# Two-layer decoder trunk on 8 cores: down weights gathered in float32, the remaining casts and the zeros moved out of the feed-forward

## The chip, the cores and the metric

The kernel runs on the 8 cores of one Trainium2 chip, each core on one sequence of the batch; the cores share no data. The metric is the device time of one execution, in microseconds, of the slowest core. Engines are TensorE (PE in the rows; PEld is its weight load), VectorE (DVE), ScalarE (ACT), GpSimd (POOL) and SyncE (SP). Here POOL computes almost nothing: it issues DMAs (those that cast from float32 to bfloat16, and the indirect ones) in program order, and waits in that order. SP issues the plain DMAs, in its own order. Both feed the same 16 DMA engines of the core.

## The reference

```python
def reference(x, positions, ...):                    # x (8, 2048, 1024) float32
    for l in range(2):
        xn = rmsnorm(x, attn_norm[l])
        x = x + token_mixer(xn, ...)                 # convolution branch and latent attention, gated, then w_o
        hn = rmsnorm(x, ffn_norm[l])
        if l == 0: x = x + (silu(hn @ w_gate) * (hn @ w_up)) @ w_down          # 1024 -> 2816 -> 1024
        else:      x = x + moe_swiglu(hn, router, w_gate_e, w_up_e, w_down_e)  # top 2 of 8, 1024 -> 1408 -> 1024
    return rmsnorm(x, final_norm)
```

## The kernel before

All weights arrive in float32 and are multiplied in bfloat16; most are cast by the DMA that loads them. The residual stream stays in SBUF (`XRES`, float32), everything else shares one buffer, `ARENA`, so most transfers read `ARENA` in the rows. Each layer runs in stages:

- **Mixer** (`pe_mixer`): projections and attention, woven together; four tiles of 512 queries (t = 0 to 3). The projections of tile t + 1 run inside the attention of tile t. For each tile SP loads two rope tables (`tables`, from `TABD`), stores the normed input to DRAM (`XND`) and copies the rotated key rows of one head to the other seven (SBUF to SBUF, 32 partitions, 224 KB: the key copy, L1784).
- **Convolution and gates** (`pe_conv`, `pe_gates`): SP loads the normed input again, tile by tile (stages "C" and "G", L1800). The first of these loads is issued once the last key projection is done, long before attention ends. POOL loads the convolution's weights (`pool_mixer`, L1556) when the projections are done, and those of the gates (`pool_gates`, L1560 to L1563) when attention ends; `w_o` (L1565) follows when the convolution is over.
- **Feed-forward, layer 0** (`pe_ffn`, `pool_ffn`): 22 chunks of 128 hidden columns, in groups of 6, 5, 6 and 5. A chunk is 64 matmuls (gate and up, 4 token tiles); after the last chunk of a group the group's down product runs, 32 matmuls per chunk. Gate and up weights have three buffers (chunk n waits for the end of chunk n - 3), down weights six (so chunk n also waits for the down product of the group of chunk n - 6).
- **Experts, layer 1** (`pe_route`, `pe_moe`): tokens are sorted into blocks by expert: the normed rows are scattered into a DRAM buffer, `XG`, which must hold zeros elsewhere. There are 8 big blocks of 512 rows and 7 small ones of 256, alternating. For each block POOL gathers tokens, gate and up weights (three parts) and down weights by indirect DMAs, with an index per row computed on the chip; a small block with the expert of the big one before it has indices out of bounds, and nothing is moved. TensorE runs up(b), then transposes the tokens of block b + 1, then down(b).

The expert weights are not gathered from the inputs but from bfloat16 copies in DRAM, `WGUB` (gate and up) and `WDB` (down), which the kernel makes itself by 128 casting DMAs from DRAM to DRAM: 88 for gate and up, 512 KB of result each, then 40 for down, of 512 or 768 KB. `pool_casts(pool, count)` issues the next `count` of them; each waits for the one two before it, so two are in flight, and POOL stands still meanwhile. They are spread: 30 at the start of layer 0's mixer, 24 ahead of chunk 2 of the feed-forward, 3 after every chunk from the third on, the rest at the start of layer 1's mixer. The zeros of `XG` (33 MB, `FILL` = 33 DMAs of 1 MB from a small zero tile `ZB`, also two in flight) are written by SP during the feed-forward.

Of the kernel before, what the change touches and what calls it, by code (L numbers as in the profile page):

```python
# [43 lines left out]
for _i in range(BIGS):  # L44
# [11 lines left out]
CASTS = [("gu", e, f, 1) for e in range(NE) for f in range(NF)] + [  # L56
    ("d", e, f, 3 if f == 8 else 2) for e in range(NE) for f in (0, 2, 4, 6, 8)]
FILL = XG_ROWS // 512
AWAY = 65536

# [157 lines left out]
def build_nc():  # L218
# [22 lines left out]
    wd_e = din("wd_e", [NE * DFE, D])  # L241
# [3 lines left out]
    WDB = nc.dram_tensor("WDB", [NE * 128, NF * D], BF16).ap()  # L245
# [6 lines left out]
    with contextlib.ExitStack() as es:  # L252
# [4 lines left out]
        ZB = es.enter_context(nc.sbuf_tensor("ZB", [128, 256], BF16))  # L257
# [66 lines left out]
        Q_T1, Q_T2 = (CF32[:, 2, :], CF32[:, 0, :]), (CF32[:, 3, :], CF32[:, 1, :])  # L324
        K_T1, K_T2 = (KT[96:128, n, 0:1024].bitcast(F32) for n in range(2))
# [181 lines left out]
        dr_in = [signal(f"dr_in{z}", SLOT_USERS[z], 16) for z in range(2)]  # L507
# [352 lines left out]
        def pe_moe(pe):  # L860
# [32 lines left out]
            def down(b):  # L893
                z = SLOT[b]
                pe.wait_ge(dr_in[z].sem, dr_in[z][b])
# [673 lines left out]
        def pool_casts(pool, count):  # L1569

            for i in range(casts_done[0], min(casts_done[0] + count, len(CASTS))):
                what, e, f, n = CASTS[i]
                row = (e * NF + f) * 128
                if what == "gu":
                    col = GU_PART[GU_OF[f]].index(f) * 2 * D
                    src, dst = wgu_e[row:row + 128, :], WGUB[GU_OF[f]][e * 128:(e + 1) * 128, col:col + 2 * D]
                else:
                    src = wd_e[row:row + n * 128, :].rearrange("(f p) d -> p f d", p=128)
                    dst = WDB[e * 128:(e + 1) * 128, f * D:(f + n) * D].rearrange("p (f d) -> p f d", f=n)
# [5 lines left out]
        def pool_ffn(pool):  # L1585
            group_of = [g for g, *_ in ffn_chunks()]
            for n, (g, size, cc, f, e) in enumerate(ffn_chunks()):
                col = e * DFE + f * 128
                if n == 2:
                    pool_casts(pool, 24)  # L1590
                    pool.wait_ge(wo_ps.sem, wo_ps[0, NT - 1, KC - 1])
# [11 lines left out]
                if n >= 3:  # L1603
                    pool_casts(pool, 3)
# [16 lines left out]
        def pool_moe(pool):  # L1621
# [25 lines left out]
            def down(b, before):  # L1647
# [3 lines left out]
                weights(DR[z], WDB, WIDX[:, b:b + 1]).then_inc(dr_in[z].sem, 16)  # L1651
# [69 lines left out]
        def _(dve):  # L1721
            dve.memset(ONESB[:], 1.0).then_inc(ones_set.sem, 1)
            dve.memset(ZB[:], 0.0).then_inc(z_set.sem, 1)
# [12 lines left out]
        def _(pool):  # L1736
            pool.dma_start(out=CB[:], in_=cb_d[:]).then_inc(cb_in.sem, 16)
            pool_w1(pool, 0)
            for l in LAYERS:
# [5 lines left out]
                pool_casts(pool, 30 if l == 0 else len(CASTS))  # L1745
                pool_mixer(pool, l)
# [8 lines left out]
        def _(sp):  # L1755
# [17 lines left out]
            for l in LAYERS:  # L1773
# [27 lines left out]
                if l == 0:  # L1801
                    sp.wait_ge(z_set.sem, z_set[0])
                    sp.wait_ge(hid.sem, hid[0, 0])
                    for n in range(FILL):
                        if n >= 2:
                            sp.wait_ge(z_done[n % 2].sem, z_done[n % 2][n - 2])
# [122 lines left out]
```

## Time and profile before

| | us |
|---|---|
| runs | 3036.8, 2957.9, 2970.7 (median 2970.7) |
| profiled execution | 2951.6; span of its slowest core (3) 2950.1 |

The stretches of core 3 in the profiled execution:

| stretch, us | stage | PE busy, us | granted clock | DMA share |
|---|---|---|---|---|
| 0 to 363 | layer 0: mixer | 267.9 | 0.91 | 0.66 |
| 363 to 689 | layer 0: convolution, gates | 318.9 | 1.00 | 0.64 |
| 701 to 1307 | layer 0: feed-forward | 471.0 | 0.89 | 0.93 |
| 1307 to 1639 | layer 1: mixer | 259.8 | 0.91 | 0.39 |
| 1639 to 1952 | layer 1: convolution, gates | 304.7 | 1.00 | 0.23 |
| 1952 to 2142 | layer 1: routing | 115.4 | 0.58 | 0.26 |
| 2142 to 2840 | layer 1: experts | 680.9 | 1.00 | 0.43 |
| 2840 to 2950 | output | 6.3 | 0.54 | 0.81 |

The granted clock is a share of TensorE's full 2.4 GHz. The DMA share is the mean busy share of the core's 16 DMA engines; since packets of several queues overlap it can pass 1. The other cores' spans are 2897.7 to 2945.3 us.

### The profile page before, as it was taken

To read this page: it belongs to the slowest core of one execution; us is meant where nothing else is said; L and a number is where in the kernel's file an instruction comes from. 1 tells how busy PE (TensorE), PEld (TensorE's weight loads), DVE (VectorE), ACT (ScalarE), POOL (GpSimd) and SP (SyncE) were. 2 spreads that over 40 slices of the span, in tenths; PEclk is the share of its full clock that TensorE was granted. 3 is DMA by queue.
4 is the path that set the end of the run, shared out by engine and by line. 5 is a ranking of instruction groups with operands and counts; after the bars stand their busy time and mean duration, and the time that the engine had idled before them with its cause. 6 is when DMAs were issued, how large, how long until landed. Compare 5 with 4: busy or idle time off the path is not lost.

```text
span 2950.1 us, 36286 instructions; the slowest of 8 cores (2897.7 to 2950.1 us)
## 1 busy us (share of the span) xinstructions
PE 2434.4 (83%) x11908; PEld 1189.5 (40%) x11908; DVE 1081.0 (37%) x1726; ACT 868.5 (29%) x1605; POOL 325.9 (11%) x395
## 2 busy tenths in 40 slices
PE   4778899999576988687788999987499999999950
PEld 1333344444232333232333444456345555555520
DVE  6654064453131313157650553332422222222236
ACT  2577812322000010023678311133222112111112
POOL 1000001001101111101000000002321111111022
PEclk8899999999788999897999999975599999999985
DMA  8895069908999994938202620002284453344158
GB/s 194 134 119 82 7 138 132 118 9 150 156 225 159 156 126 45 120 51 123 59 33 44 129 72 15 1 32 102 109 289 152 170 182 106 131 151 159 58 187 305
DMA packets 208658, 348.61 MB, mean 118 GB/s; under 512 B 60896, under 2 KB 139104, under 8 KB 201312
## 3 DMA queue, kind: packets, MB, share of 16 engines
q0 software_dynamic: 113232, 221.65, 41.6%
q1 hardware_dynamic: 95248, 124.64, 14.5%
q8 instruction: 105, 1.72, 0.2%
q14 instruction: 73, 0.60, 0.1%
HBM read 427.60 MB, written 161.74 MB: 200 GB/s over the span
## 4 chain that ended last, share of the span: by engine, by line
PE 67%; DMA 16%; issue 5%; ACT 5%; DVE 4%; POOL 1%; another core or an unknown queue 1%; ACTq 0%; SPq 0%; DVEq 0%; POOLq 0%
PE PS L626 56%; DMA WGUB<-wgu_e 7%; PE PS L703 4%; PE PS L687 3%; DMA WDB<-wd_e 3%; DMA ARENA<-w_up 2%; DMA out<-ARENA 2%; ACT ARENA L937 2%; PE PS L602 1%; DMA ARENA<-w_ukv 1%; DVE ARENA L1162 1%; ACT ARENA L945 1%; PE PS L815 1%; ACT ARENA L1021 1%
## 5 line engine op out<-in xcount | busy, mean ns | idle before, releaser
L626 PE MATMUL PS<-ARENA 128*128 128x512 bf16 (+2 forms) x8272 | 1748.2, 370 | 209.5 <-DMA ARENA<-w_up 133.8
L626 PEld LDWEIGHTS PS<-ARENA 128*128 128x128 bf16 (+1 forms) x8272 | 808.9, 99 | 1098.8 <-issue 324.1
L937 ACT ACTIVATE ARENA<-PS 128x512 bf16<-128x512 f32 (+3 forms) x640 | 302.6, 531 | 72.9 <-PE PS L690 31.6
L703 PE MATMUL PS<-ARENA 128*128 128x512 bf16 (+3 forms) x640 | 234.7, 367 | 85.2 <-ACT ARENA L937 83.9
L1031 ACT ACTIVATE ARENA<-PS 128x512 f32<-128x512 f32 (+1 forms) x165 | 82.1, 498 | 530.1 <-PE PS L626 517.1
L687 PE MATMUL PS<-ARENA 96*128 96x512 bf16 (+3 forms) x640 | 230.7, 369 | 4.7 <-DVE ARENA L1130 4.1
L626 PE MATMUL PS<-XRES,ARENA 128*128 128x512 bf16 x1012 | 222.4, 381 | 3.6 <-DVE ARENA L1521 3.6
L1511 DVE TENSOR_TENSOR ARENA<-ARENA,PS 128x512 bf16<-128x512 f32 (+1 forms) x165 | 92.9, 563 | 352.2 <-PE PS L626 340.6
L1472 DVE TENSOR_TENSOR ARENA<-ARENA,PS 128x512 bf16<-128x512 f32 x88 | 60.5, 687 | 402.1 <-PE PS L626 397.6
L988 ACT ACTIVATE ARENA<-PS 128x512 f32<-128x512 f32 x88 | 52.5, 597 | 523.0 <-PE PS L626 522.9
L973 ACT ACTIVATE ARENA<-PS 128x512 f32<-128x512 f32 x128 | 75.9, 597 | 308.1 <-PE PS L626 306.2
L1215 DVE TENSOR_TENSOR ARENA<-ARENA,PS 128x512 f32<-128x512 f32 x128 | 87.7, 687 | 189.8 <-PE PS L626 177.3
L703 PEld LDWEIGHTS PS<-ARENA 128*128 128x128 bf16 x640 | 64.3, 100 | 218.6 <-issue 195.7
L626 PEld LDWEIGHTS PS<-XRES,ARENA 128*128 128x128 bf16 x1012 | 98.9, 98 | 121.3 <-issue 6.0
L1521 DVE COPY ARENA<-PS 128x512 f32<-128x512 f32 x92 | 63.5, 691 | 199.4 <-PE PS L626 189.3
L570 ACT ACTIVATE ARENA<-XRES 128x512 bf16<-128x512 f32 x128 | 76.0, 624 | 137.5 <-PE PS L602 105.8
L1089 DVE SCALAR_TENSOR_TENSOR ARENA<-XRES,VECS,ARENA 128x512 bf16<-128x512 f32 x128 | 87.5, 746 | 77.7 <-ACT ARENA L594 77.6
L1169 DVE TENSOR_TENSOR ARENA<-PS,ARENA 64x512 bf16<-64x512 f32 x64 | 44.1, 689 | 192.5 <-ACT ARENA L947 191.3
L1481 DVE TENSOR_TENSOR XRES<-XRES,PS 128x512 f32<-128x512 f32 x128 | 87.9, 687 | 63.1 <-PE PS L626 63.1
L1582 POOL DMA_DIRECT2D WGUB<-wgu_e x88 | 46.1, 526 | 563.1 <-DMA WGUB<-wgu_e 473.2
L602 PE MATMUL PS<-ARENA,ONESB 128*128 128x512 bf16 x168 | 70.2, 443 | 36.1 <-ACT ARENA L570 31.6
L687 PEld LDWEIGHTS PS<-ARENA 96*128 96x128 bf16 x640 | 64.5, 101 | 50.9 <-issue 21.0
(130 smaller groups left out, 1483.8 us busy)
## 6 DMA issues: line engine op xcount, KB each, us to landing
WGUB<-wgu_e POOLq DMA_DIRECT2D x88, 512.0 KB, 10.6
XG<-ZB SPq DMA_DIRECT2D x33, 1024.0 KB, 24.4
YD<-ARENA SPq DMA_DIRECT2D x46, 512.0 KB, 2.8
ARENA<-XND SPq DMA_DIRECT2D x16, 1024.0 KB, 7.8
WDB<-wd_e POOLq DMA_DIRECT2D x32, 512.0 KB, 11.8
XRES<-xT SPq DMA_DIRECT2D x4, 2048.0 KB, 12.9
XND<-ARENA SPq DMA_DIRECT2D x8, 1024.0 KB, 8.5
ARENA<-w_in POOLq DMA_DIRECT2D x4, 2048.0 KB, 28.6
```

What stands on the lines that cost most here:

```text
L570: act.activation(out=SQ_OF.get(st, SQ)[no % 2], in_=stat_src(g, i), func=AF.Square).then_inc(squared.sem, 1)
L602: pe.matmul(PS[7][:], lhsT=ONESB[:], rhs=SQ_OF.get(g[1], SQ)[SQ_NO[g, i] % 2], start=i == 0, stop=i == n - 1, skip_group_check=True).then_ ...
L626: last = pe.matmul(out, lhsT=lhsT, rhs=rhs, start=i == 0, stop=i == n - 1, skip_group_check=True)
L687: mm = pe.matmul(bank[:, c0:TT], lhsT=KT[0:96, h, kc * 128:(kc + 1) * 128], rhs=QT[0:96, (8 * t + h) % Q_SLOTS, c0:TT], start=True, stop=k ...
L703: pe.matmul(PS[3 + h % 2][:, c0:TT], lhsT=V[:, kc, h // 2, 64 * (h % 2):64 * (h % 2) + 128], rhs=PT[n % 4][:, c0:TT], start=kc == 0, stop= ...
L937: act.activation(out=PT[n % 4][:, c0:TT], in_=PS[n % 3][:, c0:TT], func=AF.Exp, scale=SCALE).then_inc(prob.sem, 1)
L973: act.activation(out=G_SG[i], in_=PS[3 * (j % 2) + i][:], func=AF.Sigmoid).then_inc(gate_sig.sem, 1)
L1031: act.activation(out=M_SG[no % 2][:, 0:w], in_=PS[2 * (no % 2)][:, 0:w], func=AF.Silu).then_inc(m_silu.sem, 1)
L1089: dve.scalar_tensor_tensor(out=out, in0=XRES[:, k, tsl(t)], scalar=vcol(col), in1=RS_OF.get(st, RS_A), op0=ALU.mult, op1=ALU.mult).then_in ...
L1215: dve.tensor_tensor(out=G_SG[i], in0=G_SG[i], in1=PS[bank][:], op=ALU.mult).then_inc(gate_mul.sem, 1)
L1481: dve.tensor_tensor(out=XRES[:, j, tsl(t)], in0=XRES[:, j, tsl(t)], in1=PS[4 + no % 2][:], op=ALU.add).then_inc(ffn_res.sem, 1)
L1511: dve.tensor_tensor(out=HMID[:, f, 0:w], in0=M_SG[no % 2][:, 0:w], in1=PS[2 * (no % 2) + 1][:, 0:w], op=ALU.mult).then_inc(m_hid.sem, 1)
```

## The change

Three things.

1. `WDB` and its 40 casts go. The host lays the down weights out in six arrays `wd_e0` to `wd_e5` (one per two chunks of 128 rows, the last one), still float32, and the gather of a block's down weights is now six indirect DMAs that read float32 and cast on the way into SBUF, each with its own semaphore. TensorE waits for all six.
2. The 88 casts of gate and up are placed otherwise: 30 as before, 16 after the convolution's weight loads of layer 0, 40 ahead of chunk 2 of the feed-forward (24 before), none between the chunks, 2 at the start of layer 1's mixer.
3. The zeros of `XG` are written in layer 1's mixer: 4, 8 and 21 of the 33 DMAs behind the key copies of tiles 1, 2 and 3 on SP. Their source is no longer a 128-partition tile of its own with runs of 512 bytes but 32 unused partitions of the key buffer, with runs of 2 KB, set by POOL. In layer 1 POOL waits for all of them before it loads the gates' weights, which lie over the key buffer.

```diff
-CASTS = [("gu", e, f, 1) for e in range(NE) for f in range(NF)] + [
-    ("d", e, f, 3 if f == 8 else 2) for e in range(NE) for f in (0, 2, 4, 6, 8)]
+DN_PART = [[f, f + 1] if f + 1 < NF else [f] for f in range(0, NF, 2)]
+CASTS = [(e, f) for e in range(NE) for f in range(NF)]
+FILL_AT = (0, 0, 4, 12, FILL)
...
+        ZB = KT[96:128, 2, 0:D]
...
             def down(b):
                 z = SLOT[b]
-                pe.wait_ge(dr_in[z].sem, dr_in[z][b])
+                for q in range(len(DN_PART)):
+                    pe.wait_ge(dr_in[z][q].sem, dr_in[z][q][b])
...
         def pool_gates(pool, l):
             pool.wait_ge(pv.sem, pv[l, len(ITEMS) - 1])
+            if l == 1:
+                for i in range(2):
+                    pool.wait_ge(z_done[i].sem, z_done[i][max(z_done[i].at)])
...
                 if n == 2:
-                    pool_casts(pool, 24)
+                    pool_casts(pool, 40)
...
-                if n >= 3:
-                    pool_casts(pool, 3)
...
-                weights(DR[z], WDB, WIDX[:, b:b + 1]).then_inc(dr_in[z].sem, 16)
+                for q, fs in enumerate(DN_PART):
+                    weights(DR[z][:, fs[0] * D:(fs[-1] + 1) * D], wd_e[q], WIDX[:, b:b + 1]).then_inc(dr_in[z][q].sem, 16)
...
-                pool_casts(pool, 30 if l == 0 else len(CASTS))
+                    pool_casts(pool, 30)
+                else:
+                    pool.wait_ge(v_ones.sem, v_ones[l])
+                    pool.memset(ZB, 0.0).then_inc(z_set.sem, 1)
+                    pool_casts(pool, len(CASTS))
                 pool_mixer(pool, l)
+                if l == 0:
+                    pool_casts(pool, 16)
                 pool_gates(pool, l)
...
+            def fill(n0, n1):
+
+                for n in range(n0, n1):
+                    if n == 0:
+                        sp.wait_ge(z_set.sem, z_set[0])
+                    if n >= 2:
+                        sp.wait_ge(z_done[n % 2].sem, z_done[n % 2][n - 2])
+                    sp.dma_start(out=XG[n * 512:(n + 1) * 512, :].rearrange("(p a) d -> p a d", p=32),
+                                 in_=ZB.unsqueeze(1).to_broadcast([32, 16, D])).then_inc(z_done[n % 2].sem, 16)
...
+                    if l == 1:
+                        fill(FILL_AT[t], FILL_AT[t + 1])
```

Three places show the moves. A row is a line of code, the operation, and out<-in with its shape; "x3" is three in a row.

POOL in the feed-forward, before, from chunk 3 (its gate, up and down weights, then layer 1's first weights) to chunk 5:

```order
L1594 DMA ARENA<-w_gate 128x8x128
L1595 DMA ARENA<-w_up 128x8x128
L1600 DMA ARENA<-w_down 128x1024
L1547 DMA ARENA<-w_in 128x8x640
L1548 DMA ARENA<-wkr 128x8x64
L1549 DMA ARENA<-w_ukv 128x2x1024
L1550 DMA ARENA<-w_uq 128x3x1024
L1582 DMA WGUB<-wgu_e 128x2048 x3
L1594 DMA ARENA<-w_gate 128x8x128
L1595 DMA ARENA<-w_up 128x8x128
L1600 DMA ARENA<-w_down 128x1024
L1582 DMA WGUB<-wgu_e 128x2048 x3
```

The same place in the changed kernel:

```order
L1595 DMA ARENA<-w_gate 128x8x128
L1596 DMA ARENA<-w_up 128x8x128
L1601 DMA ARENA<-w_down 128x1024
L1549 DMA ARENA<-w_in 128x8x640
L1550 DMA ARENA<-wkr 128x8x64
L1551 DMA ARENA<-w_ukv 128x2x1024
L1552 DMA ARENA<-w_uq 128x3x1024
L1595 DMA ARENA<-w_gate 128x8x128
L1596 DMA ARENA<-w_up 128x8x128
L1601 DMA ARENA<-w_down 128x1024
```

The three casts after each chunk are gone; the loads of two chunks now follow each other.

SP in layer 1's mixer, changed kernel, from the key copy of tile 1 (the row with 32x7x512) to the loads of the convolution's and the gates' inputs; before, the same rows stood there without the `XG` rows:

```order
L1799 DMA ARENA<-ARENA 32x7x512
L1770 DMA XG<-ARENA 512x1x1024 x4
L1775 DMA ARENA<-TABD 128x1x512 x2
L1797 DMA XND<-ARENA 128x4096
L1799 DMA ARENA<-ARENA 32x7x512
L1770 DMA XG<-ARENA 512x1x1024 x8
L1775 DMA ARENA<-TABD 128x1x512 x2
L1797 DMA XND<-ARENA 128x4096
L1799 DMA ARENA<-ARENA 32x7x512
L1770 DMA XG<-ARENA 512x1x1024 x21
L1817 DMA ARENA<-XND 128x4096 x8
```

The fills now stand ahead of the rope tables of tiles 2 and 3 and ahead of the convolution's first input.

POOL at the start of the experts, before: tokens of block 0 (x4), its gate and up weights in three parts, its down weights, block 2's gate and up weights, tokens of block 1 (x2), block 2's down weights:

```order
L1630 DMA ARENA<-XG,ARENA 128x1024 x4
L1625 DMA ARENA<-WGUB,ARENA 128x4096
L1625 DMA ARENA<-WGUB,ARENA 128x8192
L1625 DMA ARENA<-WGUB,ARENA 128x10240
L1625 DMA XRES<-WDB,ARENA 128x11264
L1625 DMA ARENA<-WGUB,ARENA 128x4096
L1625 DMA ARENA<-WGUB,ARENA 128x8192
L1625 DMA ARENA<-WGUB,ARENA 128x10240
L1630 DMA ARENA<-XG,ARENA 128x1024 x2
L1625 DMA XRES<-WDB,ARENA 128x11264
```

In the changed kernel:

```order
L1629 DMA ARENA<-XG,ARENA 128x1024 x4
L1624 DMA ARENA<-WGUB,ARENA 128x4096
L1624 DMA ARENA<-WGUB,ARENA 128x8192
L1624 DMA ARENA<-WGUB,ARENA 128x10240
L1624 DMA XRES<-wd_e,ARENA 128x2048 x5
L1624 DMA XRES<-wd_e,ARENA 128x1024
L1624 DMA ARENA<-WGUB,ARENA 128x4096
L1624 DMA ARENA<-WGUB,ARENA 128x8192
L1624 DMA ARENA<-WGUB,ARENA 128x10240
L1629 DMA ARENA<-XG,ARENA 128x1024 x2
L1624 DMA XRES<-wd_e,ARENA 128x2048 x5
L1624 DMA XRES<-wd_e,ARENA 128x1024
```

One gather of down weights has become six at the same places.

## Rows read from the trace of the kernel before

**Rows 1.** Windows of core 3: stretch, length, busy us (count) by engine, PEclk, DMA, GB/s.

```profile
701.00:1307.00 606.00, 470.95 (x2057) 202.15 (x2055) 150.26 (x220) 57.72 (x95) 81.87 (x118) 0.89 0.93 133
```

**Rows 2.** Waits: engine, line <- what it waited for: us, times, longest.

```profile
PE PS L626 <- DMA ARENA<-w_up: 133.8, 13, 21.8
```

**Rows 3.** Timeline of TensorE, feed-forward: start, us, what, count [idle before <-releaser].

```profile
697.60 45.07 PE L626 MATMUL PS<-ARENA 128*128 128x512 bf16 x201 [0.29 <-DVE ARENA L1089]
764.15 16.35 PE L626 MATMUL PS<-ARENA 128*128 128x512 bf16 x64 [21.49 <-DMA ARENA<-w_up]
...
1058.49 13.97 PE L626 MATMUL PS<-ARENA 128*128 128x512 bf16 x64 [0.20 <-DMA ARENA<-w_up]
...
1229.86 15.61 PE L626 MATMUL PS<-ARENA 128*128 128x512 bf16 x64 [8.69 <-DMA ARENA<-w_up]
```

**Rows 4.** Timeline of POOL around chunks 3 and 4.

```profile
701.89 0.90 POOL L1594 DMA_DIRECT2D ARENA<-w_gate  x1 [17.59 <-PE PS L626]
...
707.36 1.14 POOL L1582 DMA_DIRECT2D WGUB<-wgu_e  x2
743.94 0.52 POOL L1582 DMA_DIRECT2D WGUB<-wgu_e  x1 [35.44 <-DMA WGUB<-wgu_e]
```

**Rows 5.** Timeline of SP's queue in the feed-forward: first start, stretch, issues.

```profile
686.37 317.63 SPq L1807 DMA_DIRECT2D XG<-ZB  x33
```

**Rows 6.** DMA issues from 680 to 701: out<-in, count, KB each, us to landing.

```profile
ARENA<-w_up POOLq DMA_DIRECT2D x1, 256.0 KB, 7.2
```

**Rows 7.** DMA issues from 1725 to 1780.

```profile
ARENA<-w_o POOLq DMA_DIRECT2D x1, 2048.0 KB, 14.2
```

**Rows 8.** Window in the last attention tile of layer 0.

```profile
297.00:363.00 66.00, 55.77 (x238) 24.06 (x237) 4.13 (x6) 58.67 (x117) 0.00 (x0) 0.90 0.00 1
```

**Rows 9.** Timeline of POOL: third and last of 24 casts, loads of chunk 2.

```profile
479.42 0.52 POOL L1582 DMA_DIRECT2D WGUB<-wgu_e  x1 [24.96 <-DMA WGUB<-wgu_e]
...
588.68 0.52 POOL L1582 DMA_DIRECT2D WGUB<-wgu_e  x1 [5.22 <-DMA WGUB<-wgu_e]
680.90 0.90 POOL L1594 DMA_DIRECT2D ARENA<-w_gate  x1 [91.70 <-PE PS L626]
```

**Rows 10.** VectorE line L1112 (the key's cosine product): idle before it, us, times.

```profile
  DMA ARENA<-TABD: 3.0, 1
```

**Rows 11.** Timeline of SP's queue in layer 1's mixer, tiles 2 and 3.

```profile
1437.47 0.65 SPq L1784 DMA_DIRECT2D ARENA<-ARENA  x1
1459.98 1.22 SPq L1760 DMA_DIRECT2D ARENA<-TABD  x2
...
1514.75 0.65 SPq L1784 DMA_DIRECT2D ARENA<-ARENA  x1
```

**Rows 12.** Timeline of POOL: gate weights, released by the end of attention, layer 1.

```profile
1639.82 0.88 POOL L1560 DMA_DIRECT2D ARENA<-w_in  x1 [87.83 <-PE PS L703]
```

**Rows 13.** Window with the first fills in flight and little else.

```profile
693.00:696.00 3.00, 1.84 (x5) 0.41 (x5) 3.00 (x5) 0.79 (x2) 0.00 (x0) 1.00 1.14 335
```

**Rows 14.** Line L1784, the key copy (224 KB): time to landing of its 8 DMAs.

```profile
DMA to landing us min/median/max: 3.2/6.1/11.7
```

**Rows 15.** DMA issues of the whole span: count, KB each, median us to landing.

```profile
ARENA<-XND SPq DMA_DIRECT2D x16, 1024.0 KB, 7.8
...
ARENA<-w_up POOLq DMA_DIRECT2D x22, 256.0 KB, 15.5
...
VECS<-vecs SPq DMA_DIRECT2D x1, 40.0 KB, 1.9
```

**Rows 16.** Windows: start of the experts, and one pair of blocks.

```profile
2140.00:2190.00 50.00, 45.93 (x233) 22.56 (x234) 7.97 (x13) 13.95 (x20) 12.27 (x13) 0.92 1.00 354
2280.00:2371.00 91.00, 89.08 (x533) 50.20 (x532) 20.49 (x34) 16.50 (x30) 13.70 (x14) 1.00 0.41 148
```

**Rows 17.** Timeline of POOL: one indirect DMA issue and the gap before it.

```profile
2139.46 1.00 POOL L1625 DMA_INDIRECT ARENA<-WGUB,ARENA  x1 [0.27 <-issue]
```

**Rows 18.** Timeline of TensorE on core 2: transposes of block 1's tokens.

```profile
2168.88 0.61 PE L872 MATMUL PS<-CB,ARENA 128*128 128x128 bf16 x8 [0.54 <-DMA ARENA<-XG,ARENA]
```

More of the change, by code:

```diff
@@ L240, in build_nc @@
     wgu_e = din("wgu_e", [NE * DFE, 2 * D])
-    wd_e = din("wd_e", [NE * DFE, D])
+    wd_e = [din(f"wd_e{q}", [NE * 128, len(fs) * D]) for q, fs in enumerate(DN_PART)]
     gfin = din("gfin", [1, D])
@@ L244, in build_nc @@
     WGUB = [nc.dram_tensor(f"WGUB{q}", [NE * 128, len(fs) * 2 * D], BF16).ap() for q, fs in enumerate(GU_PART)]
-    WDB = nc.dram_tensor("WDB", [NE * 128, NF * D], BF16).ap()
     XG = nc.dram_tensor("XG", [XG_ROWS, D], BF16).ap()
@@ L256, in build_nc @@
         ONESB = es.enter_context(nc.sbuf_tensor("ONESB", [128, 128], BF16))
-        ZB = es.enter_context(nc.sbuf_tensor("ZB", [128, 256], BF16))
         ARENA = es.enter_context(nc.sbuf_tensor("ARENA", [128, ARENA_BYTES // 2], BF16))
@@ L506, in build_nc @@
         gur_in = [[signal(f"gur_in{z}{q}", SLOT_USERS[z], 16) for q in range(len(GU_PART))] for z in range(2)]
-        dr_in = [signal(f"dr_in{z}", SLOT_USERS[z], 16) for z in range(2)]
+        dr_in = [[signal(f"dr_in{z}{q}", SLOT_USERS[z], 16) for q in range(len(DN_PART))] for z in range(2)]
         bcp = [(b, c) for b in range(NB) for c in range(4)]
@@ L1571, in pool_casts @@
             for i in range(casts_done[0], min(casts_done[0] + count, len(CASTS))):
-                what, e, f, n = CASTS[i]
+                e, f = CASTS[i]
                 row = (e * NF + f) * 128
[L1574 to L1579, printed above, removed]
+                col = GU_PART[GU_OF[f]].index(f) * 2 * D
+                src, dst = wgu_e[row:row + 128, :], WGUB[GU_OF[f]][e * 128:(e + 1) * 128, col:col + 2 * D]
                 if i >= 2:
@@ L1722, in _ @@
             dve.memset(ONESB[:], 1.0).then_inc(ones_set.sem, 1)
-            dve.memset(ZB[:], 0.0).then_inc(z_set.sem, 1)
             dve_tables(dve)
@@ L1800, in _ @@
                         sp.dma_start(out=xn_of(st, t).rearrange("p c s -> p (c s)"), in_=XND[l, t]).then_inc(xnd_in[t % 2].sem, 16)
[L1801 to L1806, printed above, removed]
-                        sp.dma_start(out=XG[n * 512:(n + 1) * 512, :].rearrange("(p a) (b d) -> p (a b) d", p=128, d=256),
-                                     in_=ZB[:].unsqueeze(1).to_broadcast([128, 16, 256])
-                                     ).then_inc(z_done[n % 2].sem, 16)
             sp.wait_ge(stage_end.sem, 3)
@@ L1910, in _shared_inputs @@
         "router": f(inp["router"]), "wgu_e": _expert_rows(inp["w_gate_e"], inp["w_up_e"]),
-        "wd_e": f(inp["w_down_e"]).reshape(NE * DFE, D), "gfin": f(inp["final_norm"]).reshape(1, D),
+        "gfin": f(inp["final_norm"]).reshape(1, D),
     }
+    wd = f(inp["w_down_e"]).reshape(NE, NF, 128, D).transpose(0, 2, 1, 3)
+    for q, fs in enumerate(DN_PART):
+        sh[f"wd_e{q}"] = f(wd[:, :, fs[0]:fs[-1] + 1, :]).reshape(NE * 128, len(fs) * D)
     return sh
```

## Prediction

> **What bounds the kernel now.** I began with the busy time by stretches. In the layer-0 feed-forward, from 701 to 1307 us, TensorE is busy for 471 of 606 us at a mean clock of 0.89, while the DMA engines are at 0.93 [rows 1]: this is the one long stage in which transfers, and not an engine, set the pace. The list of who waited for whom gives the size: TensorE waited 13 times, 133.8 us in total, for `w_up` [rows 2]. The order in time on TensorE shows the form: three chunks without a pause up to 742.7, then 21.5 us of waiting, then one chunk of 64 matmuls in 16.35 us, and so on; the only chunk that came without a real wait took 13.97 us [rows 3]. So every stall costs twice: the wait, and a slower chunk behind it. The order in time on POOL says why: it issues the loads of chunk 3 at 701.9, then layer 1's first weights and three casts of expert weights; the third cast has to wait for the first, for 35.4 us, and only then, behind the cast of 743.9, do the loads of chunk 4 go out, though their buffers had been free since about 715 [rows 4]. At the same time SP writes the 33 MB of zeros, from 686 on [rows 5].
>
> **What the change takes out of the feed-forward, and what is late next.** All casts between the chunks and all fills go. The loads of a chunk then leave as soon as its buffer is free, two chunks (27.9 us) before they are needed within a group, and one chunk (14 us) before in the second chunk of a group, since POOL waits there for the end of the previous group's down product. A `w_up` issued with little beside it landed 7.2 us after its issue [rows 6]; that fits both. Layer 1's first weights (2,688 KB in bf16) still stand ahead of chunk 4: at the price of `w_o` (2,048 KB in 14.2 us [rows 7]) they take 19 us from 707, so chunk 4 has landed near 735, before the 742.7 at which it is wanted. TensorE becomes the limit of the stage. Gain: 133.8 us of waits, and the slower chunks. Eight chunks that stand alone behind a gap average 15.9 us (16.35 the first, 15.61 the last [rows 3]), 1.95 above 13.97; times 12 gaps, 23 us. A count from the other side: 2,048 matmuls remain after 701.3, at 0.216 us 442 us, against 606 now; 164, of which some 6 us are sums and waits on VectorE that stay. I take 157, less 2 for short waits at group starts: **-155**. Bounds: -134 (waits alone) and -158.
>
> **The casts that remain.** There are 88 of 128 (40 down casts are gone). 30 stay where they are; 16 now follow the convolution's loads, in the last attention tile, where the DMA engines are idle (share 0.00 from 297 to 363) [rows 8]. They issue at about the rate of the next group, 5.2 us each (from 479.4 to 588.7, 21 steps [rows 9]), so the sixteenth issues near 297 + 14 x 5.2 = 370. POOL's gate weights, now issued when attention ends, slip by 6 to 12 us; they are needed at the start of the gates, 126 us later: nothing. The block ahead of chunk 2 grows from 24 to 40: 588.7 + 16 x 5.2 = 672, and POOL's wait there ends at 680.9 in any case [rows 9]: nothing. If each cast took over 5.7 us, chunk 2's loads would slip, but they have another 25 us before TensorE wants them. The last two go to layer 1.
>
> **Layer 1's mixer.** The down casts that ran there are gone, so the first rope table should no longer come late; VectorE waited 3.0 us for it [rows 10]: **-3** (between 0 and -5). The memset of zeros is one small POOL operation behind another, of no price. The fills now stand in SP's queue: 4 behind the key copy of tile 1, 8 behind that of tile 2, 21 behind that of tile 3, each waiting for the one two before it. Behind them on SP stand the rope tables and, behind the 21, the load of the convolution's first input, which now follows the copy of 1514.8 at once [rows 11], long ahead of its use at 1639.8, when attention ends [rows 12]. SP comes free after 19 completions. No row shows a 2 KB-run write from 32 partitions. From below: with hardly anything else in flight the old fills ran at 335 GB/s [rows 13], 1 MB in 3.1 us. From above: the key copy reads the same kind of 32 partitions; its 224 KB land in 3.2 us at best, against 1.9 for 40 KB [rows 14, 15], thus 1.3 us for 184 KB, or 7.2 us a MB (both ends in SBUF). I take 5, nearer to the middle: 19 x 5 = 95 us, SP free at 1610, input landed at 1618 (7.8 us [rows 15]). The limit is (1639.8 - 7.8 - 1514.8) / 19 = 6.2 us a fill. Price **0**, upper end 19 x 7.2 = 137, so 20 us late. The 8 fills hold SP for 19 to 43 us from 1437.5, while the next tables were issued at 1460.0 [rows 11]; they serve a tile whose key copy comes at 1514.8, so this is hidden too. POOL's gate loads wait for the fills, but again with 126 us to spare.
>
> **The experts.** Down weights are now read in float32, twice the bytes, in 6 gathers per block in place of 1. In the steady state the DMA engines are at 0.41 and TensorE at 89 of 91 us [rows 16]; the weights of a big block are asked for more than a block pair ahead, and six issues at 1.27 us [rows 17] fit in POOL's waits: nothing. The first block is another matter. From 2140 to 2190 the DMA engines are full, 354 GB/s [rows 16], and the order is: block 0's tokens, gate and up weights, down weights, block 2's gate and up weights, block 1's tokens. TensorE transposes block 1's tokens before block 0's down product, and on core 2 it already waits 0.54 us for them [rows 18]: no slack. Block 0's 2,816 KB cost 8.1 us at 354 GB/s now; by `w_o`, a float32 load cast on its way into SBUF (2,048 KB, 14.2 us to landing, some 12.2 without the 2 us of a small transfer [rows 7, 15]), they will cost 16.8. So 8 to 9 us late, and a slower start of TensorE: **+9**. Bounds: 0 (as now), and 20 if it costs what the DRAM-to-DRAM casts do (5.5 x 5.2 us).
>
> **Sum.** -155 - 3 + 9 = -149. The profiled execution took 2951.6 us (span 2950.1), 19 below the median of the runs shown and 6 below their lowest: 2951.6 - 149 = 2803. Runs without a profile come out a little higher, so I forecast **2811**.
>
> **Rivals.** (1) *The fills hold SP past the end of attention.* For it: they use a quarter of the partitions. If that doubles the price of a fill, 3.1 becomes 6.3 us, SP is free at 1634, the input lands at 1642, 2 us late; and the convolution's loads (three of 1,024 KB) run beside them and can add up to 20. The time: 2811 + 12 = 2823, up to 2833. In the trace this is a wait of TensorE for XND at the convolution's start. Chance 0.17. The Trainium skill, *SBUF — State Buffer*, "Door 1: The DMA port swizzle", says just this: bandwidth follows how many of 16 ports the partitions reach, and 32 partitions reach 8; it gives 189 GB/s for 1 MiB, which would be an estimated 5.5 us a fill and SP free near 1620. No row here shows such a write. (2) *Loads stay short in the feed-forward.* If `w_up` still takes the 15.5 us of its median today [rows 15], then in the second chunk of three groups it comes 2.4 + 15.5 - 14 = 3.9 us late (2.4 for the three issues ahead), each with a chunk 1.95 us slower: 18 us, 2829. Against it: the 7.2 us. Chance 0.12. (3) *A small block with another expert than its big one.* Its down weights can be asked for only when the big block's down product is over, 20 us before they are wanted; 16.8 us and six issues of 1.27 fill that. In two or three pairs, 4 us each: 2821. Core 3 loads for one block a pair; others may not. Chance 0.08. (4) *Slower than before.* SP's queue: if a fill cost what the key copy's median landing gives, 6.1 us for 224 KB [rows 14], or 28 us a MB, 19 of them take 530 us, the convolution starts 413 us late, and the time is 2811 + 413 = 3224. The gain is used up at (117 + 149) / 19 = 14 us a fill. Even in the crowded feed-forward 33 took 318 us, 9.6 each [rows 5], which would be 66 us late, 2877. Chance 0.03 for the two together.
>
> **Chances.** The forecast holds 0.58, and 0.02 stay for a failure that no case names. The range is 2788 to 2865: below, 157 + 3 saved, little lost in the experts, and runs close to the profile; above, rivals 1 and 2 together, the dear gather (+11 more), and part of the crowded price. A change of about 2% (2911 here) is what a measurement of this kernel tells from none; only rival 4, or a failure that I don't see, reaches it. Faster 0.95, same 0.03, slower 0.02.
>
> **What will show it.** In the changed kernel's profile: waits of TensorE for `w_up` near zero, the feed-forward near 470 us from the loads of chunk 2 to its last matmul (now 626, from 680.9 to 1307), clock 1.00 in it; DMA share near 0.9 in the last attention tile of layer 0; the last of 40 casts before 681; SP's 21 fills over before attention ends; a wait of 6 to 10 us for block 1's tokens; the pairs of blocks still 91 us. I am wrong if the gates or the convolution wait for weights, if the fills cost over 6.2 us, or if the clock sinks in the unbroken feed-forward.

## The result, and the profile after

| | before | changed |
|---|---|---|
| runs, us | 3036.8, 2957.9, 2970.7, 2952.4 | 3022.4, 2863.3, 2869.5, 2866.3 |
| median, us | 2964.3 | 2867.9 |
| profiled execution, us | 2951.6 | 2863.3 |

The ratio of the two is 0.968, with a 95% interval of 0.964 to 0.972: faster, by some 95 us, where I had forecast 149 less in the profiled execution and 2811 in the median. In some executions of either kernel all cores of one half of the chip (a die: cores 0 to 3, or 4 to 7) run at a lower clock; ratios leave these out, medians don't, so for a few experiments below I give the undisturbed executions instead.

The spans of the cores of the changed kernel:

```profile
core 0: 2826.6 us, clock 0.934
core 1: 2861.7 us, clock 0.922
core 2: 2835.3 us, clock 0.929
core 3: 2853.7 us, clock 0.927
core 4: 2788.6 us, clock 0.933
core 5: 2795.6 us, clock 0.931
core 6: 2787.5 us, clock 0.935
core 7: 2794.7 us, clock 0.933
```

I had forecast 2803 for the slowest core of the profiled execution; cores 4 to 7 lie 7 to 16 us below that, and cores 0 to 3 are 40 to 75 us behind them. By stages, each ending where the next begins: the starts are those of layer 1's memset (POOL), of its gate weight loads, and of the first token gather.

| us | before, core 3 | changed, core 1 | changed, core 4 |
|---|---|---|---|
| start to end of the feed-forward | 1307.5 | 1150.9 | 1147.8 |
| layer 1 mixer | 332.3 | 332.1 | 331.8 |
| convolution, gates, routing | 491.1 | 495.3 | 467.5 |
| experts and output | 819.2 | 883.4 | 841.5 |

**The feed-forward** is one stretch of TensorE at a granted clock of 1.00 (order in time, core 1: 1,943 matmuls, 0.217 us each); the waits and slow chunks of [rows 3] are gone, and the list of waits has no row for `w_up` any more [rows 2]:

```profile
699.86 421.76 PE L627 MATMUL PS<-ARENA 128*128 128x512 bf16 x1943 [0.29 <-DVE ARENA L1091]
```

On POOL the loads of chunk 2 leave at 683.8 and layer 1's memset starts at 1150.9, where it was 1307.5 on the slowest core before:

```profile
683.83 0.90 POOL L1595 DMA_DIRECT2D ARENA<-w_gate  x1 [12.65 <-PE PS L627]
1150.87 3.51 POOL L1741 MEMSET ARENA<- 128x4096 bf16 x1 [77.38 <-PE PS L627]
```

**The fills** on SP, the last 21 and the convolution's input behind them, then that convolution's start on TensorE (core 1, order in time of each engine; compare [rows 11, 12]):

```profile
1356.54 0.66 SPq L1799 DMA_DIRECT2D ARENA<-ARENA  x1
1357.28 111.84 SPq L1770 DMA_DIRECT2D XG<-ARENA  x21
1469.28 15.70 SPq L1817 DMA_DIRECT2D ARENA<-XND  x2
...
1481.41 0.90 PE L704 MATMUL PS<-ARENA 128*128 128x384 bf16 x3
1483.39 8.79 PE L627 MATMUL PS<-ARENA 128*128 128x512 bf16 x40 [1.08 <-DMA ARENA<-XND]
```

SP issues the last of the 21 when the 19th is complete: 112 us for 19 completions is 5.9 us a fill. The input landed 13.8 us after its issue, at 1483.0, and TensorE had waited 1.1 us for it (2.0 us on core 3).

**The experts.** Before, a big and a small block took 91 us [rows 16]. Now they take 92.1 us on core 4 and 98.1 us on core 1 (means of six pairs), and core 1 shows this at the start of every small block (order in time, excerpt; L1624 is POOL's gather of weights, L1513 VectorE's and L1033 ScalarE's half of SwiGLU):

```profile
2164.96 7.15 PE L627 MATMUL PS<-ARENA 128*128 128x256 bf16 x64
2165.90 1.00 POOL L1624 DMA_INDIRECT XRES<-wd_e,ARENA  x1 [15.05 <-PE PS L627]
...
2168.90 0.42 DVE L1513 TENSOR_TENSOR ARENA<-ARENA,PS 128x256 bf16<-128x256 f32 x1 [1.08 <-PE PS L627]
...
2171.93 0.38 ACT L1033 ACTIVATE ARENA<-PS 128x256 f32<-128x256 f32 x1 [3.65 <-PE PS L627]
2172.23 0.99 POOL L1624 DMA_INDIRECT XRES<-wd_e,ARENA  x1 [0.27 <-issue]
2173.49 0.99 POOL L1624 DMA_INDIRECT ARENA<-WGUB,ARENA  x1 [0.27 <-issue]
2174.86 0.42 DVE L1513 TENSOR_TENSOR ARENA<-ARENA,PS 128x256 bf16<-128x256 f32 x1 [5.54 <-remote]
2175.43 10.76 PE L627 MATMUL PS<-ARENA 128*128 128x256 bf16 x71 [3.32 <-DVE ARENA L1513]
2176.44 0.38 ACT L1033 ACTIVATE ARENA<-PS 128x256 f32<-128x256 f32 x1 [4.13 <-remote]
```

From 2165.9 to 2174.5 POOL issues seven indirect gathers in a row. ScalarE ends at 2172.31 what VectorE needs, yet VectorE goes on only at 2174.86, 2.6 us later. The profile, which finds no releaser in time, calls it "remote". TensorE stands still for 3.3 us, and from 2176 to 2178 its granted clock is 0.50, the lower of its two levels (1.2 GHz). Between 2170 and 2176 the DMA engines are nearly idle, for in this block the indices are out of bounds and the gathers move nothing (windows, core 1; the last three columns are granted clock, DMA share and GB/s):

```profile
2170.00:2176.00 6.00, 2.68 (x23) 2.09 (x21) 0.42 (x1) 0.38 (x1) 3.67 (x4) 0.87 0.04 0
2176.00:2178.00 2.00, 2.00 (x12) 1.43 (x10) 0.42 (x1) 0.77 (x2) 0.00 (x0) 0.50 0.71 250
```

In the list of waits core 1 has the following rows. Cores 4 to 7 have none of them; in the kernel before no core has the first two, and the third is at most 0.4 us. Cores 0, 2 and 3 have 15.3, 23.7 and 56.5 us in the first:

```profile
DVE ARENA L1513 <- remote: 58.4, 8, 17.0
ACT ARENA L1033 <- remote: 42.4, 8, 14.2
PE PS L627 <- DVE ARENA L1513: 35.9, 9, 6.6
```

At the start of every big block POOL issues seven indirect gathers in a row too (here from 2204.7 to 2213.3), and there TensorE is not held up. At the small blocks it waits 3.3 to 4.1 us on core 1; at the big ones, block 0 apart, it does not wait on core 1 and waits at most 1.0 us on core 3. Core 1:

```profile
2203.79 38.15 PE L627 MATMUL PS<-ARENA 128*128 128x512 bf16 x176
2204.73 1.00 POOL L1624 DMA_INDIRECT XRES<-wd_e,ARENA  x1 [7.83 <-PE PS L627]
...
2212.32 0.99 POOL L1624 DMA_INDIRECT ARENA<-WGUB,ARENA  x1 [0.27 <-issue]
```

In a big block the hand-offs of one kind are 3.45 us apart, in a small one 1.75 us. One hand-off to ScalarE comes some 1.7 us late here, and TensorE goes on. So it seems to take a long run of issues and close hand-offs under it; no run varies the second alone.

On core 4, which has none of this, the wait that I had forecast for block 1's tokens is there, and so is what I take for a price of the six semaphores that TensorE now passes before each down product: 0.3 to 0.5 us before its first matmul:

```profile
2011.16 1.01 PE L873 MATMUL PS<-CB,ARENA 128*128 128x128 bf16 x8 [11.10 <-DMA ARENA<-XG,ARENA]
...
2149.79 9.66 PE L627 MATMUL PS<-XRES,ARENA 128*128 128x512 bf16 x44 [0.34 <-issue]
```

### The profile page after: what moved, and what is told of

Same layout as the page of the kernel before. It is cut to its first block, busy times and chain, and to the rows that moved or that the text cites. A ratio compares the mean times of both kernels' runs of the same rounds, so it can differ in the third digit from the quotient of the medians.

```text
span 2861.7 us, 36358 instructions; the slowest of 8 cores (2787.5 to 2861.7 us)
## 1 busy us (share of the span) xinstructions
PE 2430.5 (85%) x11908; PEld 1193.6 (42%) x11908; DVE 1079.7 (38%) x1725; ACT 868.8 (30%) x1605; POOL 369.4 (13%) x431
## 4 chain that ended last, share of the span: by engine, by line
PE 75%; DMA 9%; issue 5%; DVE 5%; ACT 4%; another core or an unknown queue 2%; ACTq 0%; SPq 0%; POOL 0%; DVEq 0%; POOLq 0%
PE PS L627 66%; DMA XG<-ARENA 4%; PE PS L704 3%; PE PS L688 3%; DMA out<-ARENA 2%; ACT ARENA L939 1%; PE PS L603 1%; PE PS L816 1%; DVE ARENA L1164 1%; ACT ARENA L1023 1%; DMA YD<-ARENA 1%; DMA XRES<-xT 1%; ACT ARENA L571 1%; DVE ARENA L1091 1%
## 5 line engine op out<-in xcount | busy, mean ns | idle before, releaser
L1033 ACT ACTIVATE ARENA<-PS 128x512 f32<-128x512 f32 (+1 forms) x165 | 82.0, 498 | 592.0 <-PE PS L627 547.0
L1513 DVE TENSOR_TENSOR ARENA<-ARENA,PS 128x512 bf16<-128x512 f32 (+1 forms) x165 | 92.9, 564 | 407.2 <-PE PS L627 292.2
L1624 POOL DMA_INDIRECT XRES<-wd_e,ARENA x90 | 89.5, 994 | 172.2 <-PE PS L627 151.4
```

The source lines that it names most:

```text
L1033: act.activation(out=M_SG[no % 2][:, 0:w], in_=PS[2 * (no % 2)][:, 0:w], func=AF.Silu).then_inc(m_silu.sem, 1)
L1513: dve.tensor_tensor(out=HMID[:, f, 0:w], in0=M_SG[no % 2][:, 0:w], in1=PS[2 * (no % 2) + 1][:, 0:w], op=ALU.mult).then_inc(m_hid.sem, 1)
L1624: return pool.indirect_dma_start(out=dst, out_offset=None, in_=src[:, :], in_offset=bass.IndirectOffsetOnAxis(ap=col, axis=0), bounds_chec ...
```

## The experiments

Theory A: late hand-offs come from bursts (several in a row, with no wait between) of indirect DMAs issued by POOL. Theory B: they come from the float32 bytes and their cast. The experiments ran in groups, each on one chip (e1 to e4; e5 to e8; e9 to e12; e13 to e15). Ratios are to the kernel before on the same chip; the times of two groups come from two chips. The expectations say "die 0" for cores 0 to 3 and "die 1" for cores 4 to 7. The edits are excerpts.

**e1: one float32 gather.**

```diff
-DN_PART = [[f, f + 1] if f + 1 < NF else [f] for f in range(0, NF, 2)]
+DN_PART = [list(range(NF))]
```

> The changed kernel with its down weights, still float32, in one array and one indirect gather a block instead of six (same bytes, same cast on the way). Theory A (the late hand-offs between VectorE, ScalarE and TensorE on die 0 hang on the number of indirect DMAs that POOL issues in a row, six plus one in 8.5 us): the waits of 5.5 us of VectorE and 4.1 us of ScalarE put down to 'remote' in the second product of every small block's up phase go, core 1's pair of blocks falls from 98.5 us to about 91.5, and eight pairs and TensorE's five waits fewer per down phase save some 45 to 55 us: about 2815 us. Theory B (the float32 bytes or their cast do it, not the number of issues): the late hand-offs stay, only the waits before each down phase shorten, about 2858 us. On die 1 both say some 5 to 7 us less than the changed kernel.

Measured: 2812.1 us, ratio to before 0.952 (0.948 to 0.956). No core has a "remote" row for L1513 or L1033, and POOL has one gather where it had six. On this chip cores 4 to 7 were the slower ones, by some 20 us, and in the kernel before by 15 to 35. Core 5, start of a small block:

```profile
2148.51 19.38 PE L627 MATMUL PS<-ARENA 128*128 128x256 bf16 x176
2149.45 1.00 POOL L1624 DMA_INDIRECT XRES<-wd_e,ARENA  x1 [14.39 <-PE PS L627]
2152.93 1.00 POOL L1624 DMA_INDIRECT ARENA<-WGUB,ARENA  x1 [2.48 <-PE PS L627]
```

TensorE does its 176 matmuls at an unbroken pace. The same bytes are cast on the same way, so B falls.

**e2: the kernel before with six gathers.**

```diff
-                weights(DR[z], WDB, WIDX[:, b:b + 1]).then_inc(dr_in[z].sem, 16)
+                for q, fs in enumerate(DN_PART):
+                    weights(DR[z][:, fs[0] * D:(fs[-1] + 1) * D], WDB[q], WIDX[:, b:b + 1]).then_inc(dr_in[z][q].sem, 16)
```

> The kernel before with one thing changed: its bfloat16 copy of the down weights lies in six arrays and is gathered by six indirect DMAs a block (8 casts more, since the odd last column stands alone). Theory A (the number of issues in a row): the experts of the die 0 cores grow by about 45 to 55 us, the same 'remote' waits of VectorE and ScalarE show at the start of each small block, about 3015 us, and die 1 grows by under 10. Theory B (float32 bytes or the cast): no late hand-offs, 2965 to 2975 us.

Measured: 3007.9 us (2989.5 to 3024.6) against 2959.6 for the kernel before; ratio 1.016 (1.006 to 1.026), small, but clear of one. The same rows are there without any float32 in the gathers, so A holds; but it was cores 4 to 7 that were hit (spans 2957 to 3023, the others 2896 to 2914), not 0 to 3 as I had written. From the first token gather to the end core 5 took 917.0 us and core 1 837.5. Core 5, list of waits:

```profile
ACT ARENA L1034 <- remote: 68.1, 9, 9.8
ACT ARENA L1010 <- remote: 32.3, 6, 9.0
DVE ARENA L1514 <- remote: 26.6, 4, 8.0
```

Which half is hit seems to go with the chip: in this group the rows of the SwiGLU stand at cores 4 to 7 in each profile that has them (e2, e3, e4), in all other profiles that have them (the changed kernel, e5, e6 and e13 to e15) at cores 0 to 3. These are few chips.

**e3 and e15: three and four gathers.**

```diff
+DN_PART = [[0, 1, 2, 3], [4, 5, 6, 7], [8, 9, 10]]        # e3
+DN_PART = [[0, 1, 2], [3, 4, 5], [6, 7, 8], [9, 10]]      # e15
```

> A dose between: the changed kernel with three float32 down gathers a block (4, 4 and 3 columns of 128) instead of six. Theory A: POOL's burst at the small block is four issues instead of seven, some 5 us instead of 8.5, so the late hand-offs are about half as long and some of them fall into waits that TensorE covers: 15 to 30 us saved, about 2840 us. Theory B: within 5 us of the changed kernel, 2865 us.

> A dose between three (2819 us, no late hand-offs in the steady state) and six (2868 us): four float32 down gathers a block, so that the small block's burst is five issues, 6.4 us. If the lateness sets in with the length of the burst beyond about four issues, 2825 to 2850 us with short 'remote' waits in the small blocks; if four are still free, 2816 to 2822 us.

Measured: e3 2818.8 us, 7 above e1 on the same chip, ratio 0.954 (0.950 to 0.958). I had expected half of the loss to stay; nearly none did. e15: 2838.5 to 2852.3 in its undisturbed executions, ratio 0.965 (0.959 to 0.970). At the small blocks e3's bursts are four issues (4.8 us) and leave no "remote" wait; e15's are five (6.1 us), and VectorE is late at three of six on core 3, at one on core 2, at none on cores 0 and 1. With seven issues (8.6 us) VectorE was late at every small block of core 1. So four are free, five are at the edge, and the loss does not grow in proportion. Core 3 of e15:

```profile
2172.43 0.42 DVE L1513 TENSOR_TENSOR ARENA<-ARENA,PS 128x256 bf16<-128x256 f32 x1 [4.55 <-remote]
```

The rest of e15's late hand-offs is at block 0. What e3 has left is one long wait, at block 0 too, where POOL issues 18 in a row (core 5; 20 in e15, 24 in the changed kernel):

```profile
DVE ARENA L1513 <- remote: 18.2, 1, 18.2
ACT ARENA L1033 <- remote: 4.1, 1, 4.1
```

**e5 and e14: six gathers, spaced.**

```diff
                 for q, fs in enumerate(DN_PART):
+                    if pace is not None and q > 0:
+                        pool.wait_ge(m_ps.sem, m_ps[pace, q, 1])   # e5: small blocks; e14: block 0 too
...
-                    down(small, big)
+                    down(small, big, small)
```

> The changed kernel, six float32 gathers, but at the small blocks POOL issues only the first at once and each of the others after one more column of that block's up phase (a wait for TensorE's products, some 1.7 us apart instead of 1.27, two or more columns for the first), so that the gate and up gather behind them comes last as before. If it is the length of an unbroken burst that makes the hand-offs late (theory A1), the 'remote' waits of VectorE and ScalarE shrink to under 1 us each: 20 to 45 us less than the changed kernel on the cores that show them. If each issue delays the hand-offs for as long as it lasts, however spaced (A2), the same delay comes in smaller pieces: within 15 us of the changed kernel.

> As e5, six float32 gathers with a column of products between one and the next, now at block 0 too, where e5's trace shows TensorE, VectorE and ScalarE held up once (one 'remote' wait of 24.6 us of VectorE on core 1) while POOL issues some fifteen indirect gathers in a row. If six gathers cost nothing but their bursts, this comes to the time of one gather but for TensorE's waits for six semaphores, 2815 to 2828 us; if the first stall has another cause, as e5, 2820 to 2840.

Measured: e5 2820.5 to 2840.8 us, ratio 0.957 (0.951 to 0.963). The waits in the small blocks are gone and one at block 0 is left, though the six gathers at the big blocks are still in a row; core 1:

```profile
DVE ARENA L1513 <- remote: 24.6, 1, 24.6
ACT ARENA L1033 <- remote: 12.8, 1, 12.8
```

e14: its profiled execution took 2818.0, one more 2857.8 (core 1 alone; the others took at most 2818.4), two were disturbed, so it has no ratio. The wait at block 0 shrank to 9.8 us; 14 gathers still stand in a row there. Both say that an unbroken run of issues does the harm and not their number (A1). Six spaced gathers are still a little dearer than one: e14's cores take 839 to 843 us from the first token gather to the end, those of e11 830 to 836, on another chip. Cores 4 to 7 of the changed kernel, which have no late hand-offs, take 841 to 844 as well, and those of e6 below, with as many issues but one semaphore, 835 to 839. So the some 8 us fit TensorE's waits for six semaphores, which no run takes out alone.

**e6, e13 and e7: tiny DMAs beside one gather** (one of the three calls each, at every block but the first; their lines are 3 further down, so VectorE's is L1516 and ScalarE's L1036).

```diff
+                    for q in range(5):
+                        weights(NIX[:, q * 24:(q + 1) * 24], nix, WIDX[:, b:b + 1]).then_inc(nix_in.sem, 16)      # e6
+                        weights(NIX[:, q * 24:(q + 1) * 24], nix, WIDX[:, 0:1]).then_inc(nix_in.sem, 16)          # e13
+                        pool.dma_start(out=NIX[:, q * 24:(q + 1) * 24], in_=nix[0:128, :]).then_inc(nix_in.sem, 16)  # e7
```

> The kernel with one gather a block (2812 us), and behind it five indirect gathers with the same indices that move 96 bytes a row into a scratch tile that nobody waits for, bound for nothing where the index is out of bounds. TensorE waits for one semaphore as in e1. If the number of indirect issues in a row is the cause, the late hand-offs come back on one die, 2845 to 2870 us; if it is the bytes, the casts or TensorE's six waits, it stays at 2812 to 2818 us.

> As e6, one down gather and five indirect gathers of 96 bytes a row behind it, but the five take the indices of block 0's expert, which are in bounds, so that they move their 12 KB each. If it is the indices out of bounds (gathers that move nothing) that make the hand-offs late, 2815 to 2825 us, as with one gather alone; if the number of indirect issues in a row does it whatever they move, 2850 to 2870 us as e6.

> The same with five plain DMAs on POOL's queue of the same size (128 rows of 96 bytes) instead of the five indirect ones. If only indirect issues do it, 2812 to 2820 us and no 'remote' waits in the small blocks; if any burst of issues by POOL does, as e6.

Measured: e6 2860.5 us, ratio 0.967 (0.962 to 0.971), the time of the changed kernel, with hardly a byte more than e1. Its order in time on core 1 repeats the picture: seven issues from 2163.4 to 2172.0, the last of them the first row here:

```profile
2171.03 0.99 POOL L1628 DMA_INDIRECT ARENA<-WGUB,ARENA  x1 [0.27 <-issue]
2173.87 0.42 DVE L1516 TENSOR_TENSOR ARENA<-ARENA,PS 128x256 bf16<-128x256 f32 x1 [6.96 <-remote]
2174.44 14.50 PE L630 MATMUL PS<-ARENA 128*128 128x256 bf16 x112 [4.81 <-DVE ARENA L1516]
```

e13, whose five move their 12 KB each, took 2852.2 and 2863.4 undisturbed, ratio 0.975 (0.965 to 0.985). Core 1 has the same waits as in e6 (VectorE 44.2 us in 7, e6 43.1 in 7), so being out of bounds is not the cause. e7, with plain DMAs, took 2818.4, ratio 0.952 (0.947 to 0.956), and has no "remote" row for L1516. But POOL issues five plain ones in 2.8 us, so this burst (one indirect, five plain, one indirect) is over after 5.1 us:

```profile
2060.08 1.00 POOL L1628 DMA_INDIRECT XRES<-wd_e,ARENA  x1 [17.29 <-PE PS L630]
2061.09 2.76 POOL L1660 DMA_DIRECT2D NIX<-nix  x5
2064.12 1.05 POOL L1628 DMA_INDIRECT ARENA<-WGUB,ARENA  x1 [0.27 <-issue]
```

That is about as long as e3's harmless burst of four (4.8 us). So e7 doesn't tell indirect DMAs from plain ones: whether plain DMAs would do the same in a longer burst is open.

**e4, e8 and e12: block 1's tokens first.**

```diff
+                if i == 0:
+                    tokens(small)
                 if after < NB:
                     gate_up(after, before)
-                if small < NB:
+                if i > 0 and small < NB:
                     tokens(small)
```

> The changed kernel with POOL issuing the tokens of block 1 ahead of block 2's gate and up weights instead of behind them, at the start of the experts only. If TensorE's 11.1 us wait for block 1's tokens (core 4, 2011.16) is the queue of weights ahead of them, part of it stays, since block 0's float32 down weights are still ahead, and block 2's three gathers no longer are: 5 to 10 us less on the cores of die 1, and about as much on the slowest core, 2858 us. If the wait were only for TensorE's transposes to free the token buffers, nothing changes.

> One gather a block and block 1's tokens issued ahead of block 2's gate and up weights. TensorE's second wait for tokens (11 us in e1's list of waits, 47.2 us in 2 against 36.6 in 1 in e4's) goes: 8 to 11 us less than e1, 2801 to 2804 us. This is the version that should beat both kernels.

> The version with one gather again, on the same chip as e9, e10 and e12, to compare them: 2811 to 2820 us.

> One gather, block 1's tokens ahead of block 2's gate and up weights, on the same chip as e11: 8 to 11 us less than e11 if the 11 us wait on TensorE was on the path of the slowest core and the transfers put behind it have room; nothing if what is put later (block 2's weights) or the other cores take it up.

e4 is the changed kernel with this edit: 2862.9 us, against my 2858. e8 and e12 have one gather: 2821.0, against my 2801 to 2804, and, undisturbed, 2814.4, 2817.5 and 2829.5; e11, one gather without the edit on e12's chip, 2815.9 to 2825.3. The ratios of e12 and e11 to the kernel before are 0.954 (0.948 to 0.960) and 0.953 (0.949 to 0.957): the edit brings nothing, against my 8 to 11 us. The wait for tokens does go (core 1 of e11 has 45.3 us in 2, of e12 37.1 in 1), but another takes its place in e12, in the same stretch of core 1:

```profile
2056.23 1.29 DVE L1523 COPY ARENA<-PS 128x512 f32<-128x512 f32 x2 [18.95 <-DMA YD<-ARENA]
2057.07 5.18 PE L627 MATMUL PS<-XRES,ARENA 128*128 128x512 bf16 x13 [15.84 <-DVE ARENA L1523]
```

VectorE can't empty a result of block 0's down product, because the write of an earlier one to DRAM has not ended. By my reading it is stuck among the weights of block 2, which are now issued nearer to it, for from 1985 to 2060 the DMA engines are full (windows, e12):

```profile
1985.00:2030.00 45.00, 44.19 (x223) 21.11 (x222) 8.10 (x12) 12.58 (x19) 10.80 (x11) 0.98 1.00 269
2030.00:2060.00 30.00, 14.16 (x60) 5.94 (x58) 3.52 (x6) 0.00 (x0) 1.89 (x2) 0.74 1.00 235
```

The price at the start of the experts is one of full DMA engines, and the order only chose who paid it.

**e9 and e10: casts and fills apart**, both with one gather, beside e11.

```diff
-                    pool_casts(pool, 40)        # e9: ahead of chunk 2
+                    pool_casts(pool, 24)
...
+                if n >= 3:
+                    pool_casts(pool, 3)
...
-                if l == 0:
-                    pool_casts(pool, 16)
```

e10 puts the loop of fills back behind layer 0's gates on SP, with its own 128-partition tile and runs of 512 bytes.

> The version with one float32 gather a block, with its 88 gate and up casts back where the kernel before has casts: 30, then 24 ahead of chunk 2, then three behind each chunk until they are used up (34 casts over 12 chunks); the fills stay in the second mixer. It tells how much of the feed-forward's 157 us came from emptying POOL's queue between the chunk loads. If the casts alone hold up the chunks, TensorE's waits for w_up come back on those 12 chunks; the kernel before lost 134 us over 19 chunks with fills under way for most of them, so 20 to 85 us more than e11, 2830 to 2895 us. If it took both casts and fills to make the loads late, within 10 us of e11. The 16 casts that this takes out of the first mixer and the 16 fewer ahead of chunk 2 should give nothing back.

> The version with one gather, with the 33 fills back in the feed-forward as in the kernel before (SP, source of 128 partitions, 512-byte runs, from its own tile) and none in the second mixer; the casts stay moved. If the fills alone hold up the chunks (their 33 MB share the DMA engines with the loads), TensorE waits for w_up again while they run: 5 to 60 us more than e11. If they are hidden once POOL's queue holds no casts, within 5 us of e11, and the conversion of fills to the mixer was not needed for the gain; the start of the second mixer's convolutions, where the input lands just in time, could then be up to 1 us earlier.

Measured: e9 2865.8 us, ratio 0.969 (0.964 to 0.973), 45 above e11; layer 1's memset is at 1195.9 on core 1, where e11 has 1148.8. e10: 2832.5 in its one undisturbed execution; the memset is at 1154 to 1160. So 34 casts over 12 chunks cost 47 us alone, 3.9 a chunk, and the fills alone some 6 to 12 in all. The kernel before had both, with three casts at each of 19 chunks, and lost 157 on core 3 (127 on the core that lost least). 19 chunks at 3.9 and 12 for the fills would be an estimated 86: the two together took more from the loads than their sum. Some of the casts before were larger (768 KB of result), so part of the rest may be theirs. Rows of the waits, of e9 (core 1) and e10 (core 3), beside 133.8 before [rows 2]:

```profile
PE PS L627 <- DMA ARENA<-w_up: 34.8, 7, 8.8
```

```profile
PE PS L627 <- DMA ARENA<-w_up: 6.1, 2, 3.4
```

One gather a block beats both kernels: 2812 us on one chip (e1) and 2821 on another (e11).

## Why the prediction came out as it did

The sum was -155 - 3 + 9 = -149; the profiled executions differ by 88.3. By stages, core 3 before against core 1 after: -156.6 for everything up to the end of the feed-forward, -0.2 for layer 1's mixer, +4.2 for convolution, gates and routing, +64.2 for the experts and the output.

- **Feed-forward, -155: right.** 1307.5 - 1150.9 = 156.6 us. TensorE became the limit, at an unbroken pace and a clock of 1.00, and rival 2 (loads short) did not occur. The gain is that of the slowest core: the memset was at 1275 to 1307 on the eight cores before and is at 1146 to 1151 now.
- **The casts that remain, nothing: right.** On core 1 the sixteenth cast left at 367.8 (forecast near 370) and the last of the 40 at 670.7 (672), chunk 2's loads at 683.8 against 680.9, and no chunk waited.
- **Layer 1's mixer, -3: did not show.** The stage took 332.1 us, 332.3 before, and VectorE still waited 1.2 us (core 1) or 4.3 us (core 3) for a rope table [rows 10], though the down casts are gone. What makes that table late stays open.
- **Fills, 0: right, with nothing to spare.** I took 5 us a fill and set the limit at 6.2; they cost 5.9. The input landed in 13.8 us instead of my 7.8, with the last two fills in flight when it was issued, and TensorE waited 1.1 us: rival 1 at its very edge. The estimate from the Trainium skill, *SBUF — State Buffer*, "Door 1: The DMA port swizzle", 5.5 us a fill, was nearer to the 5.9 than my 5.
- **The first block, +9: right in its place and nearly in its size.** Core 4 waited 11.1 us for block 1's tokens, and on cores that no late hand-off touches (e11, one gather) the experts and the output take 830 to 836 us against 816 to 824 before, 13 more. In that stage e11 differs from the kernel before by the float32 source of the gathers; that these keep the DMA engines full for longer fits e12, but no run tells the bytes from the cast.
- **The steady state, nothing: this step failed.** That six issues of 1.27 us fit in POOL's waits counted POOL's time and nothing else. POOL does have that time. But on half of the cores the other engines' hand-offs come late until such a burst is over, and the pairs of blocks, forecast at 91 us, take 98.1 on core 1. The term put at nothing measured some 48 to 50 us: 883.4 us on core 1 against 844 and 843 on cores 5 and 7, thus 40, and by the comparison with e11 another 8 to 10 that fit the six semaphores. Together with 13 for the first block that makes 61 to 63, of the 64 by which this stage grew.

With one gather the total comes to 2812 and 2821, against 2811. That is in part luck: the 13 for the first block against 9, and the 3 us of the mixer that did not come, are made up in the median by the 8 us that I had added for runs without a profile (e1's median lies 0.7 us above its profiled execution). The same goes for the range, 2788 to 2865, which the changed kernel missed by only 3 us: its upper end was made of rivals 1 and 2, a dearer gather and part of rival 4, and the late hand-offs are none of these.

The prediction held no rival of this kind, though the profile of the kernel before had its signs. In routing POOL issues eight scatters in a row, four times. ScalarE had "remote" waits there on cores 0 to 3 and none on cores 4 to 7, and convolution, gates and routing together took 486 to 494 us on cores 0 to 3 and 467 to 468 on cores 4 to 7. Core 1 before:

```profile
ACT ARENA L1007 <- remote: 15.6, 4, 4.8
```

In the experts of the kernel before, block 0 apart, no burst was longer than four.

## What to carry to other kernels

An indirect DMA can cost more than its issue time on the engine that issues it: count how many stand in a row and what the other engines hand to each other meanwhile, give each DMA as many bytes as it can take, and put waits between them where they must be many. Rows of waits with a releaser that the profile can't name ("remote", within one core's own engines), on one half of the chip only, were here a price that was already being paid and that grew with the change; compare cores, not just stages. ("Remote" alone says little: cores 0 and 6, one of each half, have other such rows before and after.) Where the DMA engines are full, moving one transfer forward can move the wait to the next one.

## What the hardware did that I had not expected

- Bursts of seven indirect DMAs in a row (8.6 us) delayed hand-offs between VectorE, ScalarE and TensorE with the DMA engines nearly idle (share 0.04): one hand-off by 2.6 us in the block shown, TensorE by 3.3 to 4.1 us a small block, and a pair of blocks by 6 us. Five in a row (6.1 us) did so at some small blocks only, four (4.8 us) at none, and seven at a big block, where the hand-offs are 3.45 us apart, held TensorE up by at most 1.0 us (cores 1 and 3). It takes neither bytes nor casts nor indices out of bounds (e2, e6, e13). Why it does so is open: no run separates the semaphores' way from what POOL writes for an indirect DMA.
- It hit one half of the chip's cores, and not the same half on every chip: the medians of the halves were 53 us apart in the changed kernel and 87 in e2, though all cores run the same program, each on its own sequence.
- Casts from float32 between POOL's chunk loads cost more with fills beside them than without: 157 us for both over 19 chunks, against 47 for casts over 12 chunks and some 10 for fills alone.
- 1 MB of zeros from a 32-partition tile to DRAM, 2 KB a run, two in flight: one every 5.9 us.
